# Decode attention with a ring of twelve cache tiles, shared tiles of transposed keys and four banks for key transposes

### Which function is being tuned?

```python
D_MODEL, DEC_BATCH, DEC_SEQ, HEAD_DIM, N_HEADS = 1024, 8, 4, 64, 16
DILATED_GROUPS = ((128, 1), (512, 4), (2048, 16))

def gathered_attention(q, kv_cat, window_units, dilation, table):
    n, t, hq, dh = q.shape
    hkv = kv_cat.shape[3]
    g = hq // hkv
    lb = kv_cat.shape[1] - t
    j = jnp.arange(window_units + 1)
    idx = lb + jnp.arange(t)[:, None] - j[None, :] * dilation
    valid = idx >= 0
    kvg = kv_cat[:, jnp.maximum(idx, 0)]
    bias = rel_bias(table, j * dilation).reshape(hkv, g, -1)
    qg = q.reshape(n, t, hkv, g, dh)
    s = jnp.einsum('nthgd,ntjhd->nthgj', qg, kvg[:, :, :, 0], preferred_element_type=jnp.float32) * SCALE
    s = s + bias[None, None]
    p, lse = masked_softmax(s, valid[None, :, None, None, :])
    o = jnp.einsum('nthgj,ntjhd->nthgd', p.astype(kv_cat.dtype), kvg[:, :, :, 1]).reshape(n, t, hq, dh)
    return o, lse.reshape(n, t, hq)

def mixer_b_sample(x, caches, w_qkv, w_o, table):
    n, t, _ = x.shape
    qkv = (x @ w_qkv).reshape(n, t, N_GROUPS_B, 3, N_HEADS, HEAD_DIM)
    outs, lses, states = [], [], []
    for gi, (w, d) in enumerate(DILATED_GROUPS):
        kv_cat = jnp.concatenate([caches[gi].astype(qkv.dtype), qkv[:, :, gi, 1:3]], axis=1)
        o, lse = gathered_attention(qkv[:, :, gi, 0], kv_cat, w // d, d, table)
        ...
    y = combine_groups(outs, lses).reshape(n, t, -1) @ w_o
    return y, states
```

### Which lines change?

Three things change in the decode, and one follows from them. The ring has twelve slots. Groups 1 and 2 share one set of four kT tiles, so there are five in place of nine, and the columns of the new tokens are written into the four by GpSimd for each sample and group, where they were written once before. Key transposes have four banks, of which VectorE empties two in layer 1; scores have one bank in place of two. VectorE weighs the result of a sample (own_heads) one step earlier, at the end of a step.

```diff
-KV_SLOTS = 7
+KV_SLOTS = 12
+KEY_BANKS = 4
...
-            r["kT"] = [sb(f"dkT{n}{i}", [P, C, P + SAMPLE], F32, s) for i in range(1 + DEC * (G - 1) if G > 1 else 2)]
+            r["kT"] = [sb(f"dkT{n}{i}", [P, C, P + SAMPLE], F32, s) for i in range(1 + DEC if G > 1 else 2)]
...
-                self.bank = self.i % 3
-                self.by = int(tile.layer == 1 and self.bank == 2)
+                self.bank = self.i % KEY_BANKS
+                self.by = int(tile.layer == 1 and self.bank % 2 == 1)
...
-                        kT = (1 + DEC * (g - 1) + x.tau if g else 0) if layer else n % 2
-                        back = 1 if layer else 2
-                        free = unit_of(n - back, g) + 1 if n >= back else None
+                        kT = (1 + x.tau if g else 0) if layer else n % 2
+                        if layer == 0:
+                            free = unit_of(n - 2, 0) + 1 if n >= 2 else None
+                        elif g == 2:
+                            free = unit_of(n, 1) + 1
+                        else:
+                            free = unit_of(n - 1, 2 * g) + 1 if n else None
...
-                    if g == 0 and n >= 2:
-                        pe.wait_ge(d_sv, N - 1)
+                    if g == 0 and n:
+                        pe.wait_ge(d_sv, N)
                     pe.wait_ge(d_qd, u + 1)
+                    if g:
+                        pe.wait_ge(d_nk, 2 * n + g)
...
-                            mm = pe.matmul(bank[3 + n % 2][32 * tau:32 * tau + 32, g * (P + SAMPLE):(g + 1) * (P + SAMPLE)],
+                            mm = pe.matmul(bank[4][32 * tau:32 * tau + 32, g * (P + SAMPLE):(g + 1) * (P + SAMPLE)],
...
                 for n in range(NS + 2):
                     if 0 < n <= NS:
                         shift_max(n - 1)
-                    if n < NS:
-                        keep_keys(n, 0)
-                    if n >= 2:
+                    if G > 1:
+                        if n < NS:
+                            keep_keys(n, 0)
+                            keep_keys(n, 1)
+                        if n >= 2:
+                            sum_heads(n - 2)
+                        if n < NS:
+                            keep_keys(n, 2)
+                        if 0 < n <= NS:
+                            own_heads(n - 1)
+                    elif n >= 2:
                         own_heads(n - 2)
-                    if n < NS and G > 1:
-                        keep_keys(n, 1)
-                    if n >= 2:
                         sum_heads(n - 2)
-                    if n < NS and G > 1:
-                        keep_keys(n, 2)
...
-                for i, kT in enumerate(D["kT"]):
-                    g = (i + 3) // 4 if layer else 0
-                    last = pool.tensor_copy(kT[:, :, P:P + SAMPLE], new["k"][:, g])
+                for kT in D["kT"][0:1 if layer else 2]:
+                    last = pool.tensor_copy(kT[:, :, P:P + SAMPLE], new["k"][:, 0])
...
                         last.then_inc(d_qd, 1)
+                        if g:
+                            if n or g == 2:
+                                pool.wait_ge(d_sc, u if g == 2 else u - 1)
+                            for tau in range(DEC):
+                                last = pool.tensor_copy(D["kT"][1 + tau][:, :, P:P + SAMPLE], new["k"][:, g])
+                            last.then_inc(d_nk, 1)
```

### What did one profiled run look like?

How to read it: one execution, slowest core, us unless ns; L and a number is a source line. 1 busy time by engine, 2 the same in 40 slices (tenths; PEclk the granted TensorE clock), 3 DMA queues, 4 the chain that set the end, 5 groups by cost and what they waited for, 6 DMA issues and landing times. The chain is left out here.

```text
span 3063.6 us, 56299 instructions
## 1 busy us (share of the span) xinstructions
PE 2847.6 (93%) x23010; PEld 2684.4 (88%) x23010; DVE 1034.4 (34%) x1683; ACT 821.4 (27%) x1590; POOL 524.2 (17%) x581
## 2 busy tenths in 40 slices
PE   8999999868999998999999999999967778899998
PEld 7999989748999998999989899989955447899998
DVE  2222233645222224222243424443442222522223
ACT  2222122623222212222122424242332221322222
POOL 3222102011222201222102021102110001222210
PEclk9999999979999999999999999999979888999999
DMA  7776624013666644666423142314247873466641
GB/s 248 241 246 182 222 67 98 4 50 108 221 220 209 200 133 153 210 219 223 156 67 91 44 125 78 95 40 120 83 149 277 293 275 109 154 220 207 229 143 42
DMA packets 460485, 478.73 MB, mean 156 GB/s; under 512 B 55886, under 2 KB 433951, under 8 KB 456120
## 3 DMA queue, kind: packets, MB, share of 16 engines
q1 hardware_dynamic: 454880, 464.85, 46.3%
q0 software_dynamic: 5392, 11.67, 1.3%
q10 hardware_dynamic: 64, 0.08, 0.0%
HBM read 463.55 MB, written 198.59 MB: 216 GB/s over the span
## 5 line engine op out<-in xcount | busy, mean ns | idle before, releaser
L703 PE MATMUL bank<-sb_xh,sb_wl 128*128 128x272 f32 x4416 | 957.7, 294 | 56.0 <-DVE sb_wl L1439 28.3
L707 PE MATMUL bank<-sb_xh,sb_wh 128*128 128x272 f32 x4416 | 943.5, 290 | 0.0
L705 PE MATMUL bank<-sb_xl,sb_wh 128*128 128x272 f32 x4416 | 941.7, 290 | 0.0
L1439 DVE TENSOR_TENSOR sb_wl<-sb_raw,sb_wh 128x1024 fp32r<-128x1024 f32 (+1 forms) x340 | 454.5, 1337 | 999.0 <-ACT sb_wh L1184 990.9
L703 PEld LDWEIGHTS bank<-sb_xh,sb_wl 128*128 128x128 f32 x4416 | 711.5, 191 | 64.4 <-DVE sb_wl L1439 31.7
L705 PEld LDWEIGHTS bank<-sb_xl,sb_wh 128*128 128x128 f32 x4416 | 712.6, 191 | 0.6
L707 PEld LDWEIGHTS bank<-sb_xh,sb_wh 128*128 128x128 f32 x4416 | 708.6, 191 | 0.0
L1184 ACT CAST sb_wh<-sb_raw 128x1024 fp32r<-128x1024 f32 (+1 forms) x340 | 376.6, 1110 | 980.4 <-PE bank L707 965.2
L703 PE MATMUL bank<-sb_hh,sb_wl 128*128 128x272 f32 x1408 | 312.9, 294 | 0.0
L705 PE MATMUL bank<-sb_hl,sb_wh 128*128 128x272 f32 x1408 | 304.9, 287 | 0.0
L707 PE MATMUL bank<-sb_hh,sb_wh 128*128 128x272 f32 x1408 | 304.7, 287 | 0.0
(11 more groups left out here) (240 smaller groups left out, 2273.3 us busy)
## 6 DMA issues: line engine op xcount, KB each, us to landing
out_state_b_s<-in_cache_b_kv SPq DMA_DIRECT2D x176, 704.0 KB, 6.3
sb_dkvb<-in_cache_b_kv SPq DMA_DIRECT2D x144, 512.0 KB, 6.3
sb_raw<-in_ffn_w_gate SPq DMA_DIRECT2D x88, 512.0 KB, 3.9
sb_raw<-in_ffn_w_up SPq DMA_DIRECT2D x88, 512.0 KB, 4.3
sb_raw<-in_ffn_w_down SPq DMA_DIRECT2D x64, 704.0 KB, 4.7
sb_raw<-in_attn_b_w_qkv SPq DMA_DIRECT2D x72, 512.0 KB, 3.9
out_state_b_s<-in_cache_b_kv SPq DMA_DIRECT2D x32, 1016.0 KB, 7.7
out_state_b_s<-in_cache_b_kv SPq DMA_DIRECT2D x44, 176.0 KB
```

What stands on the lines that cost most here:

```text
L703: pe.matmul(acc(s, h), wl[slot][:, k, :], hi(k)[:, halves[h]], start=start and k == 0, stop=False)
L705: pe.matmul(acc(s, h), wh[slot][:, k, :], lo(k)[:, halves[h]], start=False, stop=False)
L707: last = pe.matmul(acc(s, h), wh[slot][:, k, :], hi(k)[:, halves[h]], start=False, stop=end)
L1439: dve.tensor_tensor(wl[j % 2][:, 0:ph.chunks, :], raw[j][:, 0:ph.chunks, :], v.bitcast(F32), ALU.subtract).then_inc(wl_rdy, 1)
```

### How fast was the old version?

| | |
|---|---|
| time, median of three | 3068.14 us |
| profiled execution, its own time | 3065.47 us |
| its span | 3063.6 us |
| mean granted clock | 0.964 |
| busy over the whole span | PE 93%, PEld 88%, DVE 34%, ACT 27%, POOL 17% |
| decode of layer 1: first cache load, last value matmul | 2261.9 us, 2538.7 us |
| in 2262 to 2542 us, busy | PE 210.0, DVE 68.7, ACT 62.6, POOL 15.1 us |
| decode of layer 0: scores of the first and the last sample | 631.1 us, 662.9 us |

### What happened to the run time?

The edit saved 2.2% of the run time.

The kernel takes 3000.2 us (median of four runs, 2998.83 to 3002.0) against 3067.77 us before: a ratio of 0.9779 with a 95% interval of 0.9763 to 0.9794. The profiled execution took 2998.83 us, its span is 2997.0 us.

The account below looks back on a forecast made before the run. In layer 1's decode neither TensorE nor the DMA engines were full; loads idled waiting for ring slots. Gapless transfers would save 44 to 53 us, so 3068 - 48 = 3020 us, range 3007 to 3038 us.

Parts of the forecast that it names:

- The transfers idle because a load waits for the tile seven places earlier: Decode of layer 1: tiles are requested only when the seventh earlier is used up; twelve slots should nearly close the gaps.
- Transfers without a gap would run at 335 to 350 GB/s, so the 75.5 MB take 216 to 225 us: Cache loads of layer 1: near-gapless transfers take 216 to 225 us where they took 269, 44 to 53 us less.
- TensorE's part of an iteration falls to about 27 us: Decode of layer 1: without 45 us of DMA waits and 9.4 us of bank waits, TensorE needs about 27 us per iteration.
- The ring gives nearly all, and banks and order only keep TensorE from being the limit: Decode of layer 1: twelve slots bring nearly all the gain; four banks and VectorE's order only stop TensorE becoming the limit.
- GpSimd's nine copies at the start become one, some 2 us: Before the first eviction: GpSimd's nine copies, 3.14 us, become one, saving some 2 us.
- The 64 new copies of GpSimd and the one bank for scores cost nothing: Copies of about 0.35 us lie beside TensorE's work and cost nothing; one score bank costs little, as VectorE reads it early.
- The rival: Memory already limits transfers, a deeper ring lengthens each, copies delay scores 22 us less 9: 3081 us; chance of slower 0.03.

### Why the direction was right and the size too small

The kernel went from 3067.8 to 3000.2 us, 67.6 us less. The main cause is the depth of the ring of cache tiles: with seven slots put back and all else changed, the kernel took 3057.0 us. With the ring at twelve and the old banks and VectorE's old order it took 3007.9 us. So the ring carries some 57 us and the banks with the order some 8; all that changed beside the ring gave 10.1 us at seven slots (ratio 0.9965). The stage below is the decode of layer 1 from its first cache load to the start of its last value matmul: 276.8 us before, 204.8 after.

- *The transfers idle because a load waits for the tile seven places earlier.* Right. In the decode of layer 1 the rate went with the slots: 296 GB/s with seven, 340 with nine, 381 with twelve, at DMA shares of 0.82, 0.91 and 1.00. TensorE's waits for tiles were 55.8, 33.2 and 15.4 us, some 10 of them the first load each time. The twelve tiles that are used in a row are used within 7.4 us (2304.0 to 2311.4 us in the trace after).
- *Transfers without a gap would run at 335 to 350 GB/s, so the 75.5 MB take 216 to 225 us.* This is the step that failed. The rate was 381 GB/s over the decode and 403 in a steady window, and 75.5 MB at 381 GB/s are 198 us; from the first to the last load issued it is 190.7 us, where it was 269. The two bounds were 308 and 312 GB/s divided by the shares of their windows, 0.92 and 0.89. That takes the rate at a full share to be the same in every window, and it was not: the same division gives 361, 374 and 381 GB/s with seven, nine and twelve slots. Why a busy share moves more bytes with more loads under way stays open. The trace before had a better bound in the view of the DMA engines over the stage, in slices of 7 us:

```profile
DMA  8998939799498957899396974979478997958160
GB/s 299 307 356 310 303 122 358 260 346 363 144 368 279 395 170 266 329 323 356 119 392 226 383 285 160 410 250 373 149 279 317 293 373 200 386 198 299 12 210 0
```

  Of the slices at a share of 0.9 or more five stand at 383 to 410 GB/s and the others at 293 to 373; at 383 GB/s the 75.5 MB are 197 us. The Trainium skill, "DMA: Bandwidth & Descriptors", section "Measured (HBM→SBUF, 128 partitions, SWDGE, issued from GpSimd)", gives 425 GB/s for a transfer of 16 MB by one core with its neighbour idle; by that the 75.5 MB would be 178 us, an estimate. These loads of 512 KB were issued by SyncE, and the traces stay below that figure: 403 GB/s over 34 us after the change, and 409 with half of the score matmuls left out.
- *TensorE's part of an iteration falls to about 27 us.* Mis-sized as well, and both terms had to be for the time to come out lower: eight samples of 27 us are 216 us. The 26.9 us are the busy time of a window of 34 us, in which the granted clock was 0.90, and were read as the work of one sample. From 2318 us on, with next to no waits left, the clock stands at 1.00 and a sample takes 24.2 us ((2440.36 - 2319.23) / 5, by the start of the probabilities' transposes in the trace after). TensorE's busy time for the same 2656 matmuls fell by 23.8 us; with seven slots put back, its clock was 0.88 again and 18.6 us of these came back. The 72.0 us of the stage are thus, within 1 us, 39.7 us of waits for tiles, 9.4 us at the key banks and 23.8 us of clock.
- *The ring gives nearly all, and banks and order only keep TensorE from being the limit.* Right in kind. With the old banks and order at twelve slots TensorE waited 8.6 us at banks and for no tile but the first, and the kernel was 7.7 us slower than with the four banks. Now TensorE's work and the transfers are equally long: leaving out half of the score matmuls shortened the stage by 3.5 us, leaving out a quarter of the ring's bytes by 3.2 us, and the two together by 25.8 us.
- *GpSimd's nine copies at the start become one, some 2 us.* Right: from the first key transposes to the first scores it is 7.4 us (2271.41 to 2278.77) in place of 9.5 (2266.23 to 2275.70), though a wait of 0.8 us for VectorE at a key bank went as well.
- *The 64 new copies of GpSimd and the one bank for scores cost nothing.* Right so far as the trace goes: no wait of TensorE for GpSimd's copies or for VectorE at the score bank is in its list after the change. The rival, in which the copies delay the scores and a deeper ring only lengthens each load, did not come. Each load did take longer (a median of 11.3 us to landing in place of 6.3), but more of them were under way.
- *Layer 0, of which the prediction says nothing.* TensorE's matmuls and its waits for keys and probabilities (3.9 and 4.0 us) are the same there, but its decode took 46.6 us in place of 39.9, since TensorE's clock rose part way before and not at all in the profiled execution after. A kernel with the same instructions there had the rise and took 39.7 us (628.9 to 668.6). In the traces of the changed kernel and the six tried beside it the clock rose there in two and stayed low in five. This is a few us of noise between executions, here on the side of the kernel before.

### What carries over to other kernels?

Where a load waits for the use of the tile N places earlier and the user takes tiles in bursts, count the tiles of a burst against N. Here seventeen of the eighteen tiles of a sample are used in about 15 of 24 us (2304.0 to 2319.2 us in the trace after), and the time fell both from seven to nine slots (3057.0 to 3021.2 us) and from nine to twelve (to 3000.2 us). Size the full rate of transfers by the best short slices of the old trace (383 to 410 GB/s here, for 381 reached), and not by the rate of its best windows divided by their busy share (335 to 351 here). Size an engine's work at the clock it will have once it no longer waits: busy time at a granted clock of 0.90 is not work that stays.

### What was not expected of the hardware?

The clock gave a third of the gain in the stage: the same 2656 matmuls were busy 209.0 us at a mean granted clock of 0.89, 203.8 at 0.88 (with the four banks and the new order), 192.5 at 0.94 and 185.2 at 0.99. With twelve slots in place of seven, 40.4 us of waits went and 18.6 us of busy time with them, so the waits cost more than their own length. One core moved 403 GB/s over 34 us with loads of 512 KB issued by SyncE. The rate at a full DMA share is not one number: rate over share was 361 GB/s with seven slots and 381 with twelve. And in layer 0 the same instructions, with the same waits of 0.55 us between, ran at the lower clock level to the end in one execution and rose half way in another, a difference of 6.9 us (46.6 against 39.7) with no cause that the program shows.
